# First 512 own frames finish attention and mixing early; their output projection, norm and 28 gate/up chunks run among the attention units of the other 512

**Trace summary.** The page is one execution under the profiler, slowest core; times in us unless marked ns, Lnnn a source line. Parts: engine busy times, 40 slices in busy tenths (PEclk is TensorE's granted clock), DMA queues, the critical chain, the costliest instruction groups (busy, mean ns, idle before and its releaser), DMA issues.

```text
span 2257.5 us, 39094 instructions; the slowest of 8 cores (2248.8 to 2257.5 us)
## 1 busy us (share of the span) xinstructions
PE 2098.9 (93%) x13431; PEld 1235.1 (55%) x13535; DVE 923.5 (41%) x2108; ACT 791.3 (35%) x1425; POOL 278.4 (12%) x373
## 2 busy tenths in 40 slices
PE   2899999999998888888798899999999999999999
PEld 1444444444655445444355566666666666666665
DVE  3344343341167877788755433333333333100000
ACT  2455554443577777777632310101010101000000
POOL 1000000000011233322333300000000000000000
PEclk9999999999999999999889999999999999999999
DMA  7843434426336555554159544433355532345551
GB/s 173 187 127 110 126 108 130 119 84 127 85 66 104 104 104 99 99 104 76 39 137 201 148 75 75 76 73 66 68 100 101 101 72 42 91 122 137 136 117 51
DMA packets 95312, 234.80 MB, mean 104 GB/s; under 512 B 14096, under 2 KB 47376, under 8 KB 88464
## 3 DMA queue, kind: packets, MB, share of 16 engines
q0 software_dynamic: 28224, 119.55, 30.3%
q1 hardware_dynamic: 66896, 112.74, 16.4%
HBM read 308.26 MB, written 43.53 MB: 156 GB/s over the span
## 4 chain that ended last, share of the span: by engine, by line
PE 78%; DMA 8%; DVE 5%; issue 4%; ACT 3%; POOL 1%; DVEq 0%; SPq 0%; ACTq 0%; another core or an unknown queue 0%; POOLq 0%
PE pS L1258 14%; PE bk L1242 14%; PE bk L576 10%; PE pS L571 9%; PE pS L1230 7%; PE bk L1230 7%; DMA x_keep<-reg 4%; PE bk L682 4%; PE pS L584 2%; DMA reg<-x_ctx 2%; DVE reg L996 2%; PE pS L602 2%; PE bk L527 1%; DVE big L1009 1%; PE bk L650 1%
## 5 line engine op out<-in xcount | busy, mean ns | idle before, releaser
L1242 PE MATMUL bk<-hown,big 128*128 128x364 bf16 (+1 forms) x2112 | 346.0, 317 | 0.0
L1258 PE MATMUL pS<-reg,mix 128*128 128x364 bf16 (+1 forms) x2112 | 324.6, 317 | 0.0
L1258 PEld LDWEIGHTS pS<-reg,mix 128*128 128x128 bf16 x2112 | 206.7, 98 | 117.8
L1242 PEld LDWEIGHTS bk<-hown,big 128*128 128x128 bf16 x2112 | 206.7, 98 | 117.8
L1283 ACT ACTIVATE big<-big 128x360 f32<-128x360 f32 x132 | 66.6, 505 | 572.2 <-DVE big L1326 567.5
L682 PE MATMUL bk<-hown,reg 128*128 128x390 bf16 (+1 forms) x1152 | 240.1, 320 | 3.0 <-DMA reg<-w_inc 2.9
L571 PE MATMUL pS<-mix,reg 128*128 128x512 bf16 x999 | 231.2, 380 | 1.7 <-issue 0.4
L576 PE MATMUL bk<-reg,mix 128*128 128x512 bf16 x1000 | 224.3, 381 | 1.3
L1230 PE MATMUL pS<-hown,big 128*128 128x364 bf16 (+1 forms) x1056 | 173.0, 317 | 1.1 <-ACT hown L1268 1.1
L824 ACT ACTIVATE reg<-pS 128x1024 bf16<-128x1024 f32 (+3 forms) x209 | 171.9, 823 | 3.7 <-PE pS L605 1.9
L1230 PE MATMUL bk<-hown,big 128*128 128x364 bf16 (+1 forms) x1056 | 173.0, 317 | 0.0
(11 more groups left out here) (144 smaller groups left out, 2323.5 us busy)
## 6 DMA issues: line engine op xcount, KB each, us to landing
reg<-x_ctx SPq DMA_DIRECT2D x32, 1024.0 KB, 5.6
big<-w_gatec POOLq DMA_DIRECT2D x44, 512.0 KB, 5.0
big<-w_upc POOLq DMA_DIRECT2D x44, 512.0 KB, 7.0
mix<-w_downc POOLq DMA_DIRECT2D x16, 1408.0 KB, 12.2
reg<-w_inc POOLq DMA_DIRECT2D x40, 512.0 KB, 8.0
reg<-x_ownT SPq DMA_DIRECT2D x16, 544.0 KB, 5.6
x_keep<-reg SPq DMA_DIRECT2D x16, 544.0 KB, 7.2
hown<-x_keep SPq DMA_DIRECT2D x16, 544.0 KB, 5.5
```

The source lines that it names most:

```text
L1242: ins = pe.matmul(pC[k % 2][:, :n], lhsT=wu[f % 3][:, kc, :], rhs=hb[:, kc, T0:T0 + n], start=kc == 0, stop=kc == 15)
L1258: ins = pe.matmul(pS[ct][:, :n], lhsT=wd[mo % 3][:, f, :], rhs=aT[:, f, T0:T0 + n], start=f == 0, stop=f == NF - 1)
```

**Old kernel.**

| | us |
|---|---|
| median of 3 runs | 2265.19 |
| lowest, highest | 2260.72, 2510.01 |
| the profiled execution's own time | 2259.32 |
| its span, slowest core | 2257.5 |
| TensorE matmuls busy | 2098.9 (93%) |
| VectorE busy | 923.5 (41%) |
| ScalarE busy | 791.3 (35%) |
| GpSimd busy | 278.4 (12%) |
| chain that ended last | PE 78%, DMA 8%, DVE 5%, issue 4%, ACT 3% |

**Reference program.**

```python
hn = rmsnorm(x, g_norm1)
q, k, v, gb, gc, hc = split(hn @ w_in)          # 2048 -> 6 x 1024
q, k = rmsnorm(q, g_q), rmsnorm(k, g_k)         # 8 heads x 128
z = (q @ k^T) / sqrt(128)
log_1mb = where(s < t, log_sigmoid(-z), 0)
after = reverse_cumsum(log_1mb) - log_1mb       # over the keys
o_attn = where(s < t, exp(log_sigmoid(z) + after), 0) @ v
u = gc * hc
o_conv = gb * (w0*u[t-2] + w1*u[t-1] + w2*u[t])
x = x + concat(rmsnorm(o_attn, g_a), rmsnorm(o_conv, g_c)) @ w_out     # 2048 x 2048
h2 = rmsnorm(x, g_norm2)
x = x + (silu(h2 @ w_gate) * (h2 @ w_up)) @ w_down                     # D_FF 5632
```

**Patch.** The units are reordered: for all heads the first 512 frames (8 units) and the sample's units come first, then for all heads the second 512 frames (16 units). The work that TensorE does among the units becomes a list of groups: the convolution's projections, which end seven units after the first part; sums for the norms of the first 512 frames; their output projection (16 chunks, convolution half `oc` and attention half `oa` apart, accumulated in `xn`); the second norm; 28 of 44 gate/up chunks for these 512 columns, the last three of which come when the last units have ended. There the sigmoid is made of Exp, Ln, Exp on ScalarE, as the units' own functions are, with a maximum on VectorE ahead and the product with the gate on GpSimd. The rear does the output projection for the other 576 columns (two tiles of 288), gate/up in two tiles for the first 28 chunks and in three (512, 288, 288) for the rest, and the down projection in three. Output-projection weights and those of the 28 chunks are loaded twice.

```diff
-            prompt(h, 1)
+            prompt(h, 0)
             part = range(16, 13, -1) if h == 0 else range(15 - 2 * h, 13 - 2 * h, -1)
             for P in part:
                 units.append(dict(seq=len(seqs), first=P == part[0], last=P == part[-1], c0=0, P=P, h=None, s=2, mask=False))
             seqs.append((None, h))
-            prompt(h, 0)
+        NEAR = len(units)
+        for h in range(8):
+            prompt(h, 1)
         NU, NS = len(units), len(seqs)
-        outs = [sq for sq, (h, s) in enumerate(seqs) if h is not None or sq == len(seqs) - 2]
+        outs = [sq for sq, (h, s) in enumerate(seqs) if h is not None or s == 7]
         n_out = {sq: k for k, sq in enumerate(outs)}
         NO = len(outs)
+        n_sq = {k: sum(seqs[sq][0] is not None for sq in outs[:k + 1]) for k in range(NO)}
...
+        groups = [("conv", i) for i in range(72)] + [("root", 0), ("root", 1)]
+        for mo in range(16):
+            groups += [("oc", mo), ("oa", mo)]
+        groups += [("root", 2), ("root", 3), ("gate", 0), ("root", 4), ("up", 0)]
+        for f in range(1, F1):
+            groups += [("gate", f), ("up", f)]
+        groups += [("root", 5), ("root", 6)]
...
+        share = [{0: 13, 128: 11, 256: 10, 384: 8}[u['c0']] for u in units] + [4] * 3
+        MID = NEAR + 7
+        left = [gi["gate", F1 - 3], NG]
...
+        while g < NG:
+            if it < NU + 3:
+                b, g1 = (MID, 72) if it < MID else (NU + 3, left[0])
+                rest = sum(group_size(groups[i]) * group_cost(groups[i]) for i in range(g, g1)) - (m * group_cost(groups[g]) if g < g1 else 0)
+                owed = min(owed, 700) + max(rest - owed, 0) * share[it] / sum(share[it:b])
+                most = 10 ** 6
+            else:
+                owed, most = 10.0 ** 9, 16
+            n = 0
+            while g < NG and n < most and group_cost(groups[g]) / 2 <= owed and soon.get(g, 0) <= it:
+                if it < NU + 3 and g >= left[0]:
+                    break
+                m += 1
+                n += 1
+                owed -= group_cost(groups[g])
...
+                    if kind == "conv" and i == 3 * c_near + 2:
+                        part_at[0] = at_g[c_near] + 3
+                        part_at[1] = max(part_at[0], last_of[seqs.index((7, 0))] + 5)
+                        soon[gi["root", 0]] = part_at[0] + 1
+                        soon[gi["root", 1]] = part_at[1] + 1
...
+                    if kind == "oa" and i == 15:
+                        soon[gi["gate", 0]] = it + 3
+                        part_at[3] = it + 4
+                        soon[gi["root", 4]] = part_at[3] + 1
+                        part_at[4] = NU + 5
+                        soon[gi["root", 5]] = part_at[4] + 1
+                    g, m = g + 1, 0
+            fill.append(n)
+            it += 1
...
         release = []
-        for c in range(24):
-            release += [(s_c, c + 1), (s_u, c + 1), (s_co, c + 1)]
+        for kind, i in groups:
+            release.append({"conv": ((s_c, s_u, s_co)[i % 3], i // 3 + 1), "root": (s_lr, i + 1), "oc": (s_vc, i + 1), "oa": (s_ua, i + 1),
+                            "gate": (s_tg, i + 1), "up": (s_su, i + 1)}[kind])
...
+            def load_gu(f):
+                if f < 2:
+                    pool.wait_ge(s_G, 72)
+                else:
+                    pool.wait_ge(s_G, gi["up", f - 2] + 1)
+                pool.dma_start(out=wgn[f % 2], in_=d["w_gatec"][f]).then_inc(s_wg[f % 2], 16)
+                pool.dma_start(out=wun[f % 2], in_=d["w_upc"][f]).then_inc(s_wu[f % 2], 16)
...
-            def conv(count):
+            here = [0, 0]
+
+            def more(count):
                 for _ in range(count):
...
+                    elif kind in ("oc", "oa"):
+                        if m == 0 and kind == "oc":
+                            pe.wait_ge(s_wo[i % 3], 16 * (i // 3 + 1))
+                            if i == 0:
+                                pe.wait_ge(s_csum, 24)
+                        if m == 0 and kind == "oa" and i == 0:
+                            pe.wait_ge(s_oc, 16)
+                        kk = 8 + m if kind == "oc" else m
+                        ins = pe.matmul(out[:, :], lhsT=wo[i % 3][:, kk, :], rhs=mix[:, kk, 0:512], start=m == 0, stop=m == 7)
+                    else:
+                        if m == 0:
+                            if kind == "gate" and i == 0:
+                                pe.wait_ge(s_hb, 16)
+                            pe.wait_ge((s_wg if kind == "gate" else s_wu)[i % 2], 16 * (i // 2 + 1))
+                        ins = pe.matmul(out[:, :], lhsT=(wgn if kind == "gate" else wun)[i % 2][:, m, :], rhs=hb0[:, m, :],
+                                        start=m == 0, stop=m == 15)
+                    if m == n_mm - 1:
                         ins.then_inc(s_G, 1)
-
-            def root_sums(i, ct, out):
-                T0, n = CTS[ct]
-                pe.wait_ge(s_hi, n_hi[i, ct])
-                pe.matmul(out[:, :n], lhsT=onesb[:, :], rhs=hi[2 * i][:, T0:T0 + n], start=True, stop=False)
-                pe.matmul(out[:, :n], lhsT=onesb[:, :], rhs=hi[2 * i + 1][:, T0:T0 + n], start=False, stop=True).then_inc(s_M, 1)
+                        here[0], here[1] = g + 1, 0
+                    else:
...
+            for it in range(NIT):
...
-                conv(fill[it] // 2)
+                more(fill[it] // 2)
                 if 0 <= it - 2 < NU:
...
+            def sigmoid(f):
+                act.wait_ge(s_nx, f + 1)
+                if f >= 1:
+                    act.wait_ge(s_ts, f)
+                act.activation(out=sgn, in_=nxn, func=AF.Exp, scale=-1.0).then_inc(s_ne, 1)
+                act.wait_ge(s_ne, f + 1)
+                act.activation(out=sgn, in_=sgn, func=AF.Ln, bias=1.0).then_inc(s_nl, 1)
+                act.wait_ge(s_nl, f + 1)
+                act.activation(out=sgn, in_=sgn, func=AF.Exp, scale=-1.0).then_inc(s_sg, 1)
...
+            def add_attn_half(mo):
+                if mo == 0:
+                    dve.wait_ge(s_rt, 2)
+                else:
+                    dve.wait_ge(s_xa, mo)
+                dve.wait_ge(s_G, gi["oa", mo] + 1)
+                dve.tensor_tensor(out=uan, in0=pX[gi["oa", mo] % 2][:, :], in1=oacc[:, 0:512], op=ALU.mult).then_inc(s_ua, 1)
+
+            def gate(f):
+                if f == 0:
+                    dve.wait_ge(s_rt, 5)
+                    dve.wait_ge(s_xa, 16)
+                else:
+                    dve.wait_ge(s_ne, f)
+                    dve.wait_ge(s_at, f)
+                dve.wait_ge(s_G, gi["gate", f] + 1)
+                dve.tensor_tensor(out=tgn, in0=pX[gi["gate", f] % 2][:, :], in1=rb0, op=ALU.mult).then_inc(s_tg, 1)
+                dve.wait_ge(s_tg, f + 1)
+                dve.tensor_scalar(out=nxn, in0=tgn, scalar1=-60.0, scalar2=None, op0=ALU.max).then_inc(s_nx, 1)
+
+            def up(f):
+                dve.wait_ge(s_G, gi["up", f] + 1)
+                dve.tensor_tensor(out=sun, in0=pX[gi["up", f] % 2][:, :], in1=rb0, op=ALU.mult).then_inc(s_su, 1)
+
+            def product(f):
+                dve.wait_ge(s_ts, f + 1)
+                dve.wait_ge(s_su, f + 1)
+                if f == 8:
+                    for i in range(4):
+                        dve.wait_ge(s_xs[i], 16 * 4)
+                dve.tensor_tensor(out=aT0[:, f, :], in0=sun, in1=tgn, op=ALU.mult).then_inc(s_at, 1)
...
+    cts = [(0, 512), (512, 288), (800, 288)]
+    NF, NM = 44, 16
...
+    outs = [(mo, ct) for mo in range(NM) for ct in (1, 2)]
+    ks = [(f, ct) for f in range(NF) for ct in ((1, 2) if f < F1 else (0, 1, 2))]
+    NJ, NK = len(outs), len(ks)
...
     def r_pool(pool):
         def load_wo(mo):
-            if mo >= 3:
-                pool.wait_ge(s_C, 3 * (mo - 3) + 3)
-            pool.dma_start(out=wo[mo % 3], in_=d["w_outc"][mo]).then_inc(s_wo[mo % 3], 16)
+            i = 16 + mo
+            pool.wait_ge(s_A, 2 * (mo - 3) + 2)
+            pool.dma_start(out=wo[i % 3], in_=d["w_outc"][mo]).then_inc(s_wo[i % 3], 16)
```

More of the change, by code:

```diff
@@ L264, in stage_all @@
         tiles = [(0, 390), (390, 390), (780, 324)]
-        work = [(g, ti) for g in range(8) for ti in range(3)]
+        work = [(g, ti) for g in range(6) for ti in range(3)] + [(6, 0), (6, 1), (7, 0), (7, 1), (6, 2), (7, 2)]
         order = (1, 2, 0)
[L267 to L280, removed]
+        wl, wl_of = [], {}
+        for c, (g, ti) in enumerate(work):
+            for k3 in range(3):
+                if c and work[c - 1][0] == g:
+                    wl_of[c, k3] = wl_of[c - 1, k3]
+                else:
+                    wl_of[c, k3] = len(wl)
+                    wl.append((g, k3))
@@ new lines, in stage_all @@
+        wl_last = {i: max(3 * c + k3 for (c, k3), j in wl_of.items() if j == i) for i in range(len(wl))}
+        c_near = work.index((7, 1))
+        groups = [("conv", i) for i in range(72)] + [("root", 0), ("root", 1)]
[5 more added lines that the diff above has]
```

(169 more changed lines are left out.)

531 lines of the change are left out of this document (292 added, 239 removed).

**Effect.** Slower: a run takes 1.3% more time than it did.

The change makes the kernel slower. The changed kernel took 2294.11 us in the median of 6 runs (lowest 2285.88), the kernel before 2263.3 us beside it; the ratio is 1.0128, 95% interval 1.0105 to 1.0151, which is 29 us. The profiled execution took 2285.88 us, its slowest core 2284.3 us. In some runs (two of six of either kernel here, five of six of the first experiment's) one die ran at a lower clock, so ratios and the differences taken from them go by the undisturbed runs, the first experiment's time is that of its one undisturbed run, and its stages are read on a core of its undisturbed die.

What follows compares the result with a forecast made beforehand. TensorE was taken to bound the kernel nearly everywhere, so only idle time and slow clock could be won; 30 + 25 + 10 - 15 = 50 us faster gave 2215 us, range 2175 to 2256.

Steps and rivals of the forecast that it cites:

- 30 + 25 + 10 = 65 us: Gains: 30 us of the middle's idle time, 25 at the join, 10 from gaps between mixer matmuls.
- 265 us leave the rear and come back in the middle as work.: Output-projection and gate/up matmuls moved from rear to middle, 0.23 us each, 265 us in all, as work there.
- I count half: 30 us: Middle: moved matmuls fill half of its 60 us of TensorE idle time, winning 30 us.
- My strongest way to a slower kernel: Middle and rear: added VectorE/ScalarE passes stall units, doubled weight traffic starves rear; about 2300 us; slower by over 2% 0.07.
- Three chunks kept for the last units save 25: Join of middle and rear, losing 27 idle us and about 13 to the clock: three kept chunks save 25.
- More of them stand in a row now, which gives 10 back: Mixer matmuls in the middle: of 50 us of gaps, 10 come back as more stand in a row.
- Against it ... 15 us.: Rear's remaining 576 frames: output and gate/up weights loaded again, 288-column tiles spread fixed cost worse; 15 us cost.

Runs made afterwards that it cites:

- the first experiment: Changed kernel with only the first three chunks of output-projection weights loaded and used for all 16 in both passes; 2243.83 us against 2259.34 for the kernel before.

**Why the prediction was wrong.**

The forecast was 2215 us, 50 us faster; measured were 2294 us in the median, a ratio of 1.0128, 29 us slower. The main cause of the slowdown is that the output projection now runs in two passes and each needs all 16 chunks of its weights: every 512 KB load serves 512 or 576 columns where it served 1088, and TensorE waits. With all but the first three of these loads left out (and the projection then computed with wrong weights) the changed kernel took 2243.8 us in one run and the kernel before, cut the same way, 2243.3 us. The loads cost 45 us in the one and 17 in the other, 28 us more, as much as the slowdown. The 45 us stand without that single run too: with these loads and those of the sample's cache left out the changed kernel took 2230.3 us, with those of the cache alone left out 2275.2.

The forecast missed by 79 us, and these loads are not all of it. The forecast's gains, 30 + 25 + 10 = 65 us, were to outweigh its cost of 15; with the loads left out the two kernels are equally fast, so the gains came to nothing in all. Two steps failed: the cost, 28 us for these loads alone in place of 15, which gave the change its sign, and the gains, which are the larger part of the miss.

- **"265 us leave the rear and come back in the middle as work."** The mechanism was right and the size high. I divided busy time by the number of matmuls; successive groups of that view overlap at their ends. Back to back a 364-column matmul takes 0.154 us and one of 512 columns 0.216, so 249 us moved. By the Trainium skill, page "TensorE: Matmul & The Clock Gate", section "Wait — 56ns, not 53.3ns?", a matmul follows another after its columns at 2.4 GHz and some 2.5 ns; the trace agrees, with 0.154 us for 364 columns. The slip cancels, since the same sum leaves and comes back: the middle took 251 us more for it.

- **"I count half: 30 us" of the middle's idle time.** For the stretch that I argued about this was too low: where gate/up runs among the units, TensorE idles in 11 of 306 us, 4%, against 14% before. With only 14 chunks moved the kernel was 23 us slower than with 28, and a chunk costs 5.6 us among the units against 6.9 in the rear. My strongest way to a slower kernel had two halves, at about 2300 us. The first, that the added passes of VectorE and ScalarE stall the units, is refuted by this. The second, that the doubled weight traffic starves the rear, came true in the output projection and not in gate/up, where TensorE was busy 782 of 785 us. But I applied one share to the whole middle. Two other stages came with the change: the first 88 units take the mixer work that 209 units had shared (30 idle us of 307), and the first pass of the output projection stands among units (37 idle us of 145). Together they ate what the chunks won: idle were 66 + 17 = 83 us before and 30 + 37 + 11 = 78 after, with a slow clock over 145 us beside it.

- **"Three chunks kept for the last units save 25" at the join of middle and rear.** This held in kind. Before, the join took 31 us with 14 us of work; after, TensorE is busy in 21.65 of the 25 us from 1363 us on. The slow clock, though, moved and did not vanish: the granted clock is 0.89 over the 145 us of the first projection pass and 0.93 over the 111 us of the second, a mean between the levels of 1.2 and 2.4 GHz. TensorE idled there in 37 and 34 us; with the projection's loads left out, in 29 and 12, and the clock was 0.93 in both. On the slowest core the mean of the whole run fell from 0.987 to 0.981.

- **"More of them stand in a row now, which gives 10 back"**, said of the mixer matmuls, in which I saw 50 us of gaps. Their busy time fell by more, from 240.1 to 211.0 us for the same 1152, but the idle time ahead of them rose from 3.0 to 14.3 us, nearly all of it waits for their weights. Of 29 us some 18 were left.

- **"Against it ... 15 us."** This is the step that decided the sign. I had read the DMA engines at 0.86 busy in the projection and saw that its weights would be loaded twice, and then priced it like an overhead; the loads alone cost 28 us more than before. The rear's projection did not get shorter in step with its matmuls: it has 67 us of them left (512 at 0.1225 us, and sums) and took 111, 44 us over, where it had been 17 over (143 for 126). With the weights left out it took 84. The first pass among the units fell from 145 to 130 us in the same run. The other half of this term was empty: sixteen 288-column matmuls follow every 1.96 us, 0.1225 us each or 0.425 ns a column, against 0.424 at 364 columns.

- **What the sum did not have.** The sample's cache, 32 loads that had been spread over 209 units, is now needed in the first 81, together with mixer weights at over twice the pace: the DMA engines are 0.78 busy there against 0.49 before, and TensorE waits 13.9 us for mixer weights, where it waited 2.9. With the cache loaded once only (wrong keys and values for the sample) the kernel took 2275.2 us, about 12 us less, all from that stage. With both kinds of loads left out it took 2230.3 us, so the two costs add. The kernel before was not run without the cache, so 12 us is the most that its crowding can have added.

- **What stays open.** With the projection's loads left out of both, the middle takes 238 us more for the 249 of matmuls that moved in, a win of 11 us, and the rear's projection loses 15: it took 128 us for 126 us of matmuls before and takes 84 for 67 after. Of these 17 us, 7 are a wait of the sums for frames, whose own loads and stores no run left out. In the projection's first pass 29 us of 130 stay idle even without the loads. The trace puts 7 of them to the first projection weights, which even that kernel loads, 10 to the unit's own chain and 6 to sums for the norms; no run took these away. GpSimd's additions there are not much of it: cut to 8 columns they shortened the stage from 145 to 134 us, and the whole by an amount that the intervals do not separate from nothing. Part of the chunks' win also only pays back what the reordering took: mixer matmuls no longer stand among the later units, and with 14 chunks in place of 28 those units run at 21 idle us in 200.

**What to carry to other kernels.**

Before a stage is split to fill another stage's idle time, divide its transfers by its columns: weights that are streamed for each pass are paid per pass. Here a projection whose DMA engines were 0.77 busy over 143 us, 0.86 in the middle of it, gave back 32 us when 59 us of its matmuls left. Ask of each stretch of the new order, not of the average, what it loads per unit of work; the chunks here were worth moving, and the stages that had to come ahead of them lost more than they won. A cheap control settles such a case: leave out the same loads in both kernels and compare the two gains.

**What the runs showed of the hardware.**

VectorE's passes grow long beside GpSimd's, if both their inputs come from SBUF. In the first projection pass of the changed kernel (timeline, core 5) a VectorE pass over 512 bf16 columns took 2.80 us, where the median of its line is 0.68, and ended after two GpSimd additions that had run beside it:

```profile
984.89 1.28 POOL L628 TENSOR_TENSOR reg<-reg,big 128x512 f32<-128x512 f32 x1
985.14 2.80 DVE L1276 SCALAR_TENSOR_TENSOR reg<-reg 128x512 bf16<-128x512 bf16 x1
986.12 1.26 POOL L623 TENSOR_TENSOR reg<-reg 128x512 f32<-128x512 f32 x1
```

With GpSimd's passes cut to 8 columns, VectorE's busy time in this stage fell from 102.62 to 71.77 us, with as many instructions (140 and 141). The groups of the stage tell which passes it was: first the changed kernel, then the one with GpSimd's passes cut. L1276 reads two tiles in SBUF, L1210 one in PSUM (`bk`) and one in SBUF.

```profile
L1276 DVE SCALAR_TENSOR_TENSOR reg<-reg 128x512 bf16<-128x512 bf16 x21 | 22.6, 1078 | 2.0 <-ACT reg L1027 1.9
L1210 DVE TENSOR_TENSOR reg<-bk,reg 128x512 f32<-128x512 f32 x16 | 11.0, 685 | 17.4 <-POOL reg L623 13.8 <-PE bk L875 3.5
```

```profile
L1276 DVE SCALAR_TENSOR_TENSOR reg<-reg 128x512 bf16<-128x512 bf16 x21 | 14.4, 684 | 4.4 <-ACT reg L1027 4.4
L1210 DVE TENSOR_TENSOR reg<-bk,reg 128x512 f32<-128x512 f32 x16 | 11.0, 689 | 24.5 <-POOL reg L623 21.6 <-PE bk L875 2.9
```

The pass with two SBUF inputs took 1078 ns in the mean beside GpSimd's long passes and 684 without them; the one with a PSUM input took 685 and 689. The Trainium skill, page "GPSIMD Engine Reference", section "Key points", says that GpSimd shares its SBUF interfaces with VectorE and that VectorE's passes with two SBUF inputs contend; the trace agrees, with these means. The stage was 11 us shorter without them, and the whole by no amount that the intervals show.

Transfers on one queue slow those on another: with most of the projection weights of GpSimd's queue left out, the same frames of SyncE's queue landed in 3.1 us in place of 5.5, and the stores in 3.9 in place of 6.3.
